# Turning x and the memory with VectorE's 32x32 transposes, and loading them and their weights by quarters of the contraction

## The chip, the core and the metric

The kernel runs on one core of one Trainium2 chip. The metric is the device time of one execution in microseconds (us). TensorE multiplies, ScalarE (ACT) and VectorE (DVE) prepare operands and take results away, GpSimd (POOL) does small jobs and its own transfers, and SyncE (SP) issues most of the transfers into the on-chip memory of 128 partitions.

## The reference

One decoder layer over 256 tokens of width 2048, all in float32. What matters here is its beginning:

```python
proj = x @ w_in                         # x (256, 2048), w_in (2048, 6144)
...                                     # stick-breaking and differential attention on proj
x  = layer_norm(alpha * x + mixed @ w_o)
q  = x @ w_mq
kv = mem @ w_mkv                        # mem (256, 2048), w_mkv (2048, 4096)
...                                     # cross-attention, norm, then the retrieval over 16384 experts
```

Both x and mem come in with tokens as rows. For a product over the 2048 columns (the contraction), TensorE wants the contraction on the partitions, so both have to be turned once.

## The kernel before

Every float32 matrix is used as a sum of two parts, `hi` (rounded) and `lo` (the rest), and every product as hi*hi + hi*lo + lo*hi. The weights stream through a ring of eight slots `raw` of 512 KB (`weight_ring`): one slot holds 256 contraction rows of 512 output columns, and is called a slice here. Eight slices make a panel, two panels a pair, and w_in has six pairs, so slices 0 to 95. For each slice SP issues the load, ScalarE writes `w_hi` (`split_hi`, L1025), VectorE writes `w_lo` (`split_lo`, L1573), and TensorE multiplies and then raises `w_used`. ScalarE may be four slices ahead of TensorE; SP may refill a slot when `lo_ready` says that VectorE has read it, which makes eight slices.

The order on each engine is the order of the code, and the engines meet by semaphores. In the first pair the code is written out, because x arrives at the same time. SP's loads stand in one queue: a quarter of x's columns (`load_x`, `x_landed`), two slices, a quarter of x, two slices, and so on up to slice 7, then slices 8 to 15 as slots come free, then mem in one transfer of 2 MB (L383), then slice 16 and on.

TensorE begins with idle matmuls of zeros (`keep_clock`), then turns the first quarter of x (`turn`, L498, into four banks of its accumulator), and ScalarE and VectorE write p0 (hi) and p4 (lo) of each group of two blocks of 128 columns from there (`copy_turned` L1003, `turned_lo` L1565, which raises `turned_taken`). The product of slice j waits for `turned_taken` of j + 1. The other quarters of x are turned after slices 0, 2 and 4. In the first two pairs a slice is eight matmuls of 512 columns (L540) and eight of 256 (L548); from slice 32 on it is twelve of 512 (L509).

mem is turned in the last panel of w_in, one group of four transposes after each slice, into the places of p0 and p4 that this slice has freed. Then come attention's first products and, when `turned_taken` has reached 16, the first product with mem (L512).

GpSimd meanwhile clears a scratch table in HBM by sixteen transfers of 1 MB, one at each fifth slice (L1409, at `w_used` of 4, 9, 14, ...). ScalarE issues four small loads after slice 7's `split_hi`.

Of the kernel before, what the change touches and what calls it, by code (L numbers as in the profile page):

```python
# [9 lines left out]
F32 = mybir.dt.float32  # L10
F32R = mybir.dt.float32r
U32 = mybir.dt.uint32
ALU = mybir.AluOpType
# [3 lines left out]
P = 128  # L17
# [32 lines left out]
def layer_program(nc, x, mem, w_in, sb_gain, df_lambda, df_gain, w_o, ln1_g, ln1_b, w_mq, w_mkv,  # L50
# [21 lines left out]
    x_rows = x[0].rearrange("(t p) n -> p t n", p=P)  # L72
    mem_rows = mem[0].rearrange("(t p) n -> p t n", p=P)
    out_rows = out[0].rearrange("(t p) n -> p t n", p=P)
# [7 lines left out]
    with ExitStack() as ctx:  # L82
# [64 lines left out]
        gain_bias = [[r[:, n * D:(n + 1) * D] for n in range(2)] for r in (ta, r4)]  # L147
        x_in, mkT, x2 = rows(r5), blocks(r5), rows(r5)
        mem_in, mv, key_scores = rows(r6), rows(r6), rows(r6)

# [199 lines left out]
        HELD = 3  # L350
        QUERY_LOADS = PQ0 * (PS // RAW)

# [4 lines left out]
        def _(sp):  # L357
            def load_x(qs):
                for q in qs:
                    cols = slice(q * BANK, (q + 1) * BANK)  # L360
                    sp.dma_start(x_in[:, :, cols], x_rows[:, :, cols]).then_inc(x_landed[q], 16)

            def load_pair(w, i, pair, first=False):
                for j in range(PS):
                    if not (first and j < RAW):
                        sp.wait_ge(lo_ready, pair * PS + (j + 1 - RAW))
                    cols = w[0][:, bass.ds(i * 2 * BANK + (j // NS) * BANK, BANK)]
# [3 lines left out]
                    if first and j in (1, 3, 5):  # L371
                        load_x([(j + 1) // 2])

            def load_panel(w, q, at):

                for j in range(NS):
                    sp.wait_ge(lo_ready, at * NS + (j + 1 - RAW))
                    src = w[0][:, q * BANK:(q + 1) * BANK].rearrange("(s k p) n -> s p k n", s=NS, p=P)[j]
                    sp.dma_start(raw[j].rearrange("p (k n) -> p k n", k=SK), src).then_inc(w_landed[j], 16)

            load_x([0])
            load_pair(w_in, 0, 0, first=True)
            sp.dma_start(mem_in, mem_rows).then_inc(mem_landed, 16)  # L383
            with sp.Fori(1, IN_PAIRS) as i:
                load_pair(w_in, i, i)
            with sp.Fori(0, MEM_PANELS // 2) as i:
                load_pair(w_mkv, i, i + MKV0)
            load_panel(w_mkv, MEM_PANELS - 1, WO_AT - 1)
            for q in range(NP):
                load_panel(w_o, q, WO_AT + q)  # L390
            load_panel(w_mkv, MEM_PANELS, MV_AT)
            for w, first_pair in ((w_mq, MQ0), (w_mo, MO0)):
# [97 lines left out]
        def _(pe):  # L490
# [110 lines left out]
            def turn_x(q):  # L601
                pe.wait_ge(x_landed[q], 16)
                for g in (2 * q, 2 * q + 1):
                    turn(x_in, g, g)
# [12 lines left out]
            panel("rows", 0, IN_PAIRS - 1, xT, flip=1)  # L617
            pe.wait_ge(mem_landed, 16)
            for j in range(NS):
                slices("rows", [NS + j], IN_PAIRS - 1, xT, 0, 1)  # L620
                if j > 0:
                    turn(mem_in, j - 1, 8 + j - 1)
            turn(mem_in, 7, 15)

# [366 lines left out]
        def _(act):  # L991
# [7 lines left out]
            def copy_turned(dst, nth, groups):  # L999

                for g in groups:
                    act.wait_ge(turned, nth + g + 1)
                    nc.scalar.activation(dst[:, g * 2 * T:(g + 1) * 2 * T], ps[:, 4 + (nth + g) % 4, :],  # L1003
                                         ACT.Copy).then_inc(turned_hi, 1)

            def copy_turned_norm(nth, pair, first=0):

                for g in range(first, 8):
                    act.wait_ge(turned, nth + g + 1)
                    nc.scalar.activation(p1[:, g * 2 * T:(g + 1) * 2 * T], ps[:, 4 + g % 4, :], ACT.Copy)\  # L1010
                        .then_inc(turned_hi, 1)
                    if 2 <= g < 6:
                        split_hi(pair, [g + 2])

            def split_hi(pair, js, start=False):

                for j in js:
                    nth = pair * (PS // RAW) + j // RAW + 1
                    if isinstance(pair, int) and nth > QUERY_LOADS:
                        act.wait_ge(w_landed[j % RAW], QUERY_LOADS * 16 + (nth - QUERY_LOADS) * 64)  # L1020
                    else:
                        act.wait_ge(w_landed[j % RAW], nth * 16)
# [24 lines left out]

            copy_turned(p0, 0, range(2))
            split_hi(0, range(2), start=True)
            copy_turned(p0, 0, range(2, 4))  # L1050
            split_hi(0, range(2, 4), start=True)
            split_hi(0, [4])
            copy_turned(p0, 0, range(4, 6))
            split_hi(0, range(5, 7))
            copy_turned(p0, 0, range(6, 8))
            split_hi(0, [7])
# [21 lines left out]
            for g in range(6):  # L1078
                copy_turned(p0, 8, [g])
                if g < 5:  # L1080
                    split_hi(last, [14 + g])
            copy_turned(p0, 8, [6])
            take("rows", df_v, BANK, last, 1, 0)
            copy_turned(p0, 8, [7])
            split_hi(last, [19])
# [467 lines left out]
        def _(dve):  # L1553
# [14 lines left out]
            def split_lo(pair, js):  # L1568


                for j in js:
                    dve.wait_ge(hi_ready, pair * PS + j + 1)
                    nc.vector.tensor_tensor(w_lo[j % SPLIT], raw[j % RAW], w_hi[j % SPLIT].bitcast(F32),  # L1573
                                            ALU.subtract).then_inc(lo_ready, 1)

            nc.vector.memset(r1[:, 0:P + 256], 0.0).then_inc(idle_tile_set, 1)
# [4 lines left out]
            turned_lo((p0, p4), 0, range(4, 6))  # L1581
            split_lo(0, range(5, 7))
            turned_lo((p0, p4), 0, range(6, 8))
            split_lo(0, [7])
# [30 lines left out]
            with dve.Fori(2, IN_PAIRS - 1) as pair:  # L1615
                split_lo(pair, range(4, 20))
            split_lo(IN_PAIRS - 1, range(4, 8))

# [18 lines left out]
            for g in range(8):  # L1637
                turned_lo((p0, p4), 8, [g])
                if g < 5:
                    split_lo(IN_PAIRS - 1, [14 + g])  # L1640
# [605 lines left out]
```

## Time and profile before

| | us |
|---|---|
| median of 3 runs (lowest, highest) | 2285.22 (2284.69, 2286.28) |
| the profiled execution's own time | 2282.95 |
| its span in the profile | 2281.2 |
| TensorE busy | 2263.7 (99%) |
| VectorE busy | 1715.8 (75%) |
| ScalarE busy | 1116.2 (49%) |

The span is what the instructions cover, and the 1.8 us beside it lie around them. The profiled execution is 2.3 us faster than the median of the runs. Times within the span are counted from its start. A busy share near 100% says that the engine is hardly ever seen waiting, and the views below say where a change of its work would show.

### The profile page before, as it was taken

What the parts mean: (1) busy time and instruction counts of PE and PEld (TensorE: products, weight loads), DVE (VectorE), ACT (ScalarE), POOL (GpSimd) and SP (SyncE); (2) the same over time, 40 slices, a digit from 0 to 9 for tenths busy, and PEclk for the clock granted to TensorE, in tenths of its full rate; (3) what the DMA queues carried; (4) which work ended last, traced back from release to release, by engine and by line L of the source; (5) the groups of instructions that cost most, each with busy time, mean ns of one, the idle gap of its engine ahead of it and who ended that gap; (6) DMA issues with size and microseconds to landing.
All of it is one profiled execution on the core that took longest, in us unless ns stands there. A gap on an engine that the chain in (4) does not pass through costs nothing.

```text
span 2281.2 us, 44834 instructions
## 1 busy us (share of the span) xinstructions
PE 2263.7 (99%) x15667; PEld 2105.9 (92%) x15667; DVE 1715.8 (75%) x2312; ACT 1116.2 (49%) x1477; POOL 623.9 (27%) x443
## 2 busy tenths in 40 slices
PE   9999999999999999999999999999999999999997
PEld 8888899888998899999999999999999998999996
DVE  5544566656644587999999999998688887777767
ACT  4444556543443344545555545554545455445454
POOL 1000100000001027877756666556100000004000
PEclk9999999999999999999999999999999999999999
DMA  9878643576554667888888888888998997779874
GB/s 370 271 267 270 195 145 120 168 268 189 180 183 133 184 172 146 193 195 194 196 195 198 197 194 196 196 196 207 281 338 310 320 314 271 255 269 291 299 235 143
DMA packets 334146, 509.91 MB, mean 224 GB/s; under 512 B 68688, under 2 KB 216400, under 8 KB 326512
## 3 DMA queue, kind: packets, MB, share of 16 engines
q1 hardware_dynamic: 284832, 441.69, 63.4%
q0 software_dynamic: 48528, 66.36, 12.2%
q8 instruction: 52, 0.85, 0.2%
q10 hardware_dynamic: 704, 0.75, 0.1%
q14 instruction: 30, 0.25, 0.0%
HBM read 485.33 MB, written 21.23 MB: 222 GB/s over the span
## 4 chain that ended last, share of the span: by engine, by line
PE 98%; DVE 2%; ACT 0%; issue 0%; DVEq 0%; ACTq 0%
PE ps L838 30%; PE ps L873 19%; PE ps L509 19%; PE ps L512 11%; PE ps L879 10%; PE ps L540 3%; PE ps L548 1%; PE ps L782 1%; PE ps L757 1%; PE ps L571 1%; PE ps L498 0%; PE ps L819 0%; PE ps L595 0%; DVE split_ring L1573 0%; DVE region L1781 0%; PE ps L670 0%
## 5 line engine op out<-in xcount | busy, mean ns | idle before, releaser
L1573 DVE TENSOR_TENSOR split_ring<-weight_ring,split_ring 128x1024 fp32r<-128x1024 f32 x288 | 351.1, 1228 | 282.1 <-ACT split_ring L1025 269.8
L1480 POOL DMA_INDIRECT gates_scratch<-sb_gains x256 | 490.2, 1915 | 241.4 <-ACT sb_gains L1209 123.2
L838 PE MATMUL ps<-parts,u_hi 128*128 128x240 f32 x4096 | 498.7, 274 | 0.0
L873 PE MATMUL ps<-e_pair,v_hi 128*128 128x480 f32 x2016 | 478.5, 378 | 0.5 <-DVE first_out_t L2046 0.5
L838 PEld LDWEIGHTS ps<-parts,u_hi 128*128 128x128 f32 x4096 | 477.2, 190 | 0.0
L1025 ACT ACTIVATE split_ring<-weight_ring 128x1024 fp32r<-128x1024 f32 x288 | 303.0, 1058 | 338.2 <-PE ps L509 219.9
L2038 DVE TENSOR_TENSOR v_lo<-v_raw,v_hi 128x1024 fp32r<-128x1024 f32 x252 | 308.4, 1224 | 167.1 <-ACT v_hi L1296 164.3
L1214 ACT ACTIVATE u_hi<-u_turned 128x1024 fp32r<-128x1024 f32 x256 | 271.9, 1062 | 329.4 <-DVE u_turned L1897 261.5
L1296 ACT ACTIVATE v_hi<-v_raw 128x1024 fp32r<-128x1024 f32 x252 | 267.3, 1061 | 325.9 <-PE ps L879 265.2
L873 PEld LDWEIGHTS ps<-e_pair,v_hi 128*128 128x128 f32 x2016 | 359.8, 188 | 43.9 <-DVE first_out_t L2046 0.9
L1897 DVE STREAM_TRANSPOSE u_turned<-u_raw 128x1024 f32<-128x1024 f32 x256 | 316.2, 1236 | 17.0 <-PE ps L838 12.5
L1903 DVE TENSOR_TENSOR u_lo<-u_turned,u_hi 128x1024 fp32r<-128x1024 f32 x256 | 302.9, 1184 | 0.0
L879 PEld LDWEIGHTS ps<-e_pair,v_lo 128*128 128x128 f32 x2016 | 264.8, 189 | 14.1 <-DVE v_lo L2038 0.4
L838 PE MATMUL ps<-parts,u_lo 128*128 128x240 f32 x2048 | 270.0, 274 | 0.0
L879 PE MATMUL ps<-e_pair,v_lo 128*128 128x240 f32 x2016 | 268.9, 274 | 0.0
L509 PE MATMUL ps<-split_ring,parts_to 128*128 128x512 f32 x1152 | 266.1, 391 | 0.0
L509 PEld LDWEIGHTS ps<-split_ring,parts_to 128*128 128x128 f32 x1152 | 215.0, 188 | 44.3
L838 PEld LDWEIGHTS ps<-parts,u_lo 128*128 128x128 f32 x2048 | 248.5, 190 | 0.0
L512 PE MATMUL ps<-parts,split_ring 128*128 128x256 f32 x1536 | 188.5, 284 | 0.7 <-issue 0.7
L512 PEld LDWEIGHTS ps<-parts,split_ring 128*128 128x128 f32 x1536 | 185.4, 192 | 1.0 <-issue 0.9
L509 PE MATMUL ps<-split_ring,parts 128*128 128x512 f32 x708 | 161.2, 389 | 0.0
L509 PEld LDWEIGHTS ps<-split_ring,parts 128*128 128x128 f32 x708 | 132.8, 188 | 27.8 <-DVE parts L1720 0.3
(272 smaller groups left out, 1666.9 us busy)
## 6 DMA issues: line engine op xcount, KB each, us to landing
u_raw<-in_peer_u_dram SPq DMA_DIRECT2D x1024, 128.0 KB
v_raw<-in_peer_v_dram SPq DMA_DIRECT2D x256, 512.0 KB
weight_ring<-in_w_in_dram SPq DMA_DIRECT2D x96, 512.0 KB
weight_ring<-in_w_mkv_dram SPq DMA_DIRECT2D x64, 512.0 KB
gates_scratch<-temps POOLq DMA_DIRECT2D x16, 1024.0 KB, 7.4
weight_ring<-in_w_o_dram SPq DMA_DIRECT2D x32, 512.0 KB
weight_ring<-in_w_mq_dram SPq DMA_DIRECT2D x32, 512.0 KB
weight_ring<-in_w_mo_dram SPq DMA_DIRECT2D x32, 512.0 KB
```

The source lines that it names most:

```text
L509: m = nc.tensor.matmul(ps[:, b0 + nb, :], a[kk][:, nb * P:(nb + 1) * P], w[:, k * BANK:(k + 1) * BANK], start=first and n == 0, stop=last)
L512: m = nc.tensor.matmul(ps[:, b0 + nb // 2, (nb % 2) * T:(nb % 2 + 1) * T], w[:, k * BANK + nb * P:k * BANK + (nb + 1) * P], a[kk], start=f ...
L838: m = nc.tensor.matmul(ps[:, b, 0:ET], u[:, k * P:(k + 1) * P], x2T[n][kk][:, 0:ET], start=not done and kk == 0 and n == 0, stop=done and ...
L873: return nc.tensor.matmul(ps[:, tile, 0:PAIR], v_hi[slot][:, tile * P:(tile + 1) * P], e_pair[e][:, b * PAIR:(b + 1) * PAIR], start=start, ...
L879: return nc.tensor.matmul(ps[:, tile, 0:ET], v_lo[slot][:, tile * P:(tile + 1) * P], e_pair[e][:, b * PAIR:b * PAIR + ET], start=False, st ...
L1025: nc.scalar.activation(w_hi[j % SPLIT], raw[j % RAW], ACT.Copy).then_inc(hi_ready, 1)
L1214: nc.scalar.activation(u_hi[slot][:, :], u_t[slot][:, :], ACT.Copy).then_inc(u_hi_ready, 1)
L1480: pool.indirect_dma_start(gates_by_one, bass.IndirectOffsetOnAxis(ap=idx_all[:, j:j + 1], axis=0), gate_all[:, j:j + 1], None, compute_op= ...
L1573: nc.vector.tensor_tensor(w_lo[j % SPLIT], raw[j % RAW], w_hi[j % SPLIT].bitcast(F32), ALU.subtract).then_inc(lo_ready, 1)
L1897: nc.vector.transpose(u_t[slot][:, :].rearrange("p (k c r) -> p c k r", k=KB // 2, c=4), u_raw[slot][:, :].rearrange("p (c k s) -> p c k s ...
L1903: nc.vector.tensor_tensor(u_lo[slot][:, :], u_t[slot][:, :], u_hi[slot][:, :].bitcast(F32), ALU.subtract).then_inc(u_lo_ready, 1)
L2038: nc.vector.tensor_tensor(lo[:, :], v_raw[n % 4][:, :], hi[:, :].bitcast(F32), ALU.subtract)\
```

## The change

It has four parts.

1. x and mem are loaded otherwise: partition 32q + i holds, for each group g of 32 tokens, token 32g + i's columns 512q to 512q + 511. x comes in four pieces n of 128 columns of each quarter q, each piece in four transfers (one for each q) of runs of 512 bytes; mem in four transfers of runs of 2 KB.
2. VectorE turns 32x32 blocks (`nc.vector.transpose`) from `x_in` to `x_turned` (for mem into `mem_turned`), so that partition 32q + s holds contraction rows 512q + 32k + s, k from 0 to 15. ScalarE and VectorE take hi and lo from there and not from TensorE's accumulator.
3. The weights that meet x and mem (all of w_in and w_mkv) are loaded in the same order of the contraction: a slice is now four transfers of 128 KB, each to 32 partitions. w_o, w_mq and w_mo are loaded as before.
4. TensorE's 64 transposes are gone, its idle matmuls at the start go from 5 and 2 to 15, and mem's turning stands on VectorE in the last pair of w_in, before the `split_lo` of slices 84 to 87.

```diff
+    x_quarters = x[0].rearrange("(g i) (q c) -> q i g c", i=32, q=4)
+    mem_quarters = mem[0].rearrange("(g i) (q c) -> q i g c", i=32, q=4)
...
-                for q in qs:
-                    cols = slice(q * BANK, (q + 1) * BANK)
-                    sp.dma_start(x_in[:, :, cols], x_rows[:, :, cols]).then_inc(x_landed[q], 16)
+                for n in qs:
+                    cols = slice(n * P, (n + 1) * P)
+                    for q in range(4):
+                        dst = x_in[32 * q:32 * q + 32, :].rearrange("p (g c) -> p g c", g=T // 32)
+                        sp.dma_start(dst[:, :, cols], x_quarters[q][:, :, cols]).then_inc(x_landed[n], 16)
...
+                rows_of = w[0].rearrange("(q k s) n -> q s k n", q=4, k=KB)
...
+                    for q in range(4):
+                        dst = raw[j % RAW][32 * q:32 * q + 32, :].rearrange("p (k n) -> p k n", k=SK)
+                        sp.dma_start(dst, rows_of[q][:, k:k + SK, cols]).then_inc(w_landed[j % RAW], 16)
...
-            sp.dma_start(mem_in, mem_rows).then_inc(mem_landed, 16)
+            for q in range(4):
+                dst = mem_in[32 * q:32 * q + 32, :].rearrange("p (g c) -> p g c", g=T // 32)
+                sp.dma_start(dst, mem_quarters[q]).then_inc(mem_landed, 16)
...
-            keep_clock(7, r1, 5, 256)
+            keep_clock(7, r1, 15, 256)
             pe.wait_ge(consts_ready, 1)
...
-            turn_x(0)
-            keep_clock(7, r1, 2, 256)
             for j in range(NS):
                 pe.wait_ge(turned_taken, j + 1)
                 joined_slices([j], 0, 0)
-                if j in (0, 2, 4):
-                    turn_x(j // 2 + 1)
...
+            def copy_memory(g):
+                act.wait_ge(turned, 16)
+                act.wait_ge(w_used, (2 * IN_PAIRS - 1) * NS + g + 1)
+                nc.scalar.activation(p0[:, g * 2 * T:(g + 1) * 2 * T], mem_turned[:, g * 2 * T:(g + 1) * 2 * T],
+                                     ACT.Copy).then_inc(turned_hi, 1)
...
+            def x_parts(n):
+                by_group = x_in.rearrange("p (g k s) -> p k g s", g=T // 32, k=KB)
+                by_token = x_turned.rearrange("p (k g r) -> p k g r", k=KB, g=T // 32)
+                dve.wait_ge(x_landed[n], 64)
+                nc.vector.transpose(by_token[:, 4 * n:4 * n + 4], by_group[:, 4 * n:4 * n + 4]).then_inc(turned, 2)
+                for g in (2 * n, 2 * n + 1):
+                    part = slice(g * 2 * T, (g + 1) * 2 * T)
+                    dve.wait_ge(turned_hi, g + 1)
+                    nc.vector.tensor_tensor(p4[:, part], x_turned[:, part], p0[:, part].bitcast(F32),
+                                            ALU.subtract).then_inc(turned_taken, 1)
...
-            turned_lo((p0, p4), 0, range(2))
+            x_parts(0)
             split_lo(0, range(2))
-            turned_lo((p0, p4), 0, range(2, 4))
+            x_parts(1)
             split_lo(0, range(2, 5))
...
```

On SP, the start of the program. `region_54` is x's place, `weight_ring` the slices; each row is one transfer or a run of equal ones. Before:

```order
L361 DMA region_54<-in_x_dram 128x2x512
L370 DMA weight_ring<-in_w_in_dram 128x2x512 x2
L361 DMA region_54<-in_x_dram 128x2x512
L370 DMA weight_ring<-in_w_in_dram 128x2x512 x2
L361 DMA region_54<-in_x_dram 128x2x512
```

And with the change:

```order
L367 DMA region_54<-in_x_dram 32x8x128 x4
L378 DMA weight_ring<-in_w_in_dram 32x2x512 x8
L367 DMA region_54<-in_x_dram 32x8x128 x4
L378 DMA weight_ring<-in_w_in_dram 32x2x512 x8
L367 DMA region_54<-in_x_dram 32x8x128 x4
```

The order of the pieces is the same; each of them is four transfers to 32 partitions now, so slice 4's last one is the 32nd transfer where it was the 8th.

On VectorE, the start, with the semaphores that each row waits for. Before:

```order
L1565 TENSOR_TENSOR parts_to_58<-ps,parts_to_58 128x512 [waits turned_hi] x2
L1573 TENSOR_TENSOR split_ring<-weight_ring,split_ring 128x1024 [waits hi_ready] x2
L1565 TENSOR_TENSOR parts_to_58<-ps,parts_to_58 128x512 [waits turned_hi] x2
L1573 TENSOR_TENSOR split_ring<-weight_ring,split_ring 128x1024 [waits hi_ready] x3
L1565 TENSOR_TENSOR parts_to_58<-ps,parts_to_58 128x512 [waits turned_hi] x2
```

And with the change, where `region_53` is the turned x:

```order
L1605 STREAM_TRANSPOSE region_53<-region_54 128x1024 [waits x_landed0]
L1609 TENSOR_TENSOR parts_to_58<-region_53,parts_to_58 128x512 [waits turned_hi] x2
L1597 TENSOR_TENSOR split_ring<-weight_ring,split_ring 128x1024 [waits hi_ready] x2
L1605 STREAM_TRANSPOSE region_53<-region_54 128x1024 [waits x_landed1]
L1609 TENSOR_TENSOR parts_to_58<-region_53,parts_to_58 128x512 [waits turned_hi] x2
L1597 TENSOR_TENSOR split_ring<-weight_ring,split_ring 128x1024 [waits hi_ready] x3
L1605 STREAM_TRANSPOSE region_53<-region_54 128x1024 [waits x_landed2]
```

The third transpose stands behind the `split_lo` of slices 2, 3 and 4, and the wait for slice 4's landing is now in front of it.

On TensorE, around the last panel of w_in. Before, the last two groups of transposes and attention's first products:

```order
L509 MATMUL ps<-split_ring,parts_to_58 128x512 x12
L498 MATMUL ps<-ident,region_55 128x128 x4
L509 MATMUL ps<-split_ring,parts_to_58 128x512 x12
L498 MATMUL ps<-ident,region_55 128x128 x8
L637 MATMUL ps<-region_50,temps 128x256
```

And with the change:

```order
L535 MATMUL ps<-split_ring,parts_to_58 128x512 x192
L648 MATMUL ps<-region_50,temps 128x256
```

The last two panels are 192 matmuls in a row with nothing between them.

## Rows read from the trace of the kernel before

**Rows 1.** The page: busy time by engine, and the chain that ended last, by engine.

```profile
PE 2263.7 (99%) x15667; PEld 2105.9 (92%) x15667; DVE 1715.8 (75%) x2312; ACT 1116.2 (49%) x1477; POOL 623.9 (27%) x443
...
PE 98%; DVE 2%; ACT 0%; issue 0%; DVEq 0%; ACTq 0%
```

**Rows 2.** Timeline, 0 to 40 us: start, duration, engine, line; idle before and its releaser.

```profile
1.42 4.36 PE L595 MATMUL ps<-region 128*128 128x256 f32 x10 [1.42 <-DVE region L1576]
...
5.61 1.06 PE L498 MATMUL ps<-ident,region 128*128 128x128 f32 x8
...
6.50 1.03 PE L595 MATMUL ps<-region 128*128 128x256 f32 x4
...
8.44 2.06 PE L540 MATMUL ps<-parts_to,split_ring 128*128 128x512 f32 x8 [0.91 <-ACT split_ring L1025]
...
15.17 1.06 ACT L1025 ACTIVATE split_ring<-weight_ring 128x1024 fp32r<-128x1024 f32 x1 [0.26 <-DMA weight_ring<-in_w_in_dram]
...
21.43 2.00 PE L540 MATMUL ps<-parts_to,split_ring 128*128 128x512 f32 x8
...
22.29 0.75 POOL L1409 DMA_DIRECT2D gates_scratch<-temps  x1 [17.02 <-PE ps L548]
...
24.22 1.04 PE L498 MATMUL ps<-ident,region 128*128 128x128 f32 x8
...
25.01 2.08 PE L540 MATMUL ps<-parts_to,split_ring 128*128 128x512 f32 x8
...
30.68 2.00 PE L540 MATMUL ps<-parts_to,split_ring 128*128 128x512 f32 x8
...
33.47 2.00 PE L540 MATMUL ps<-parts_to,split_ring 128*128 128x512 f32 x8
```

**Rows 3.** The chain that ended last, in order of time: start, duration, engine.

```profile
100.67 157.79 PE ps L509 x696
258.46 0.44 PE ps L498 x4
...
277.69 0.45 PE ps L498 x4
...
278.65 1.02 ACT region L1031
...
280.94 4.09 PE ps L512 x32
```

**Rows 4.** The page and the grouped lines of 0 to 60 us: busy, mean ns.

```profile
L1897 DVE STREAM_TRANSPOSE u_turned<-u_raw 128x1024 f32<-128x1024 f32 x256 | 316.2, 1236 | 17.0 <-PE ps L838 12.5
...
L1573 DVE TENSOR_TENSOR split_ring<-weight_ring,split_ring 128x1024 fp32r<-128x1024 f32 x21 | 25.3, 1224 | 11.0 <-ACT split_ring L1025 10.4
L1025 ACT ACTIVATE split_ring<-weight_ring 128x1024 fp32r<-128x1024 f32 x21 | 21.9, 1059 | 14.5 <-PE ps L548 13.6 <-issue 0.6 <-DMA weight_ring<-in_w_in_dram 0.3
...
L1565 DVE TENSOR_TENSOR parts_to<-ps,parts_to 128x512 fp32r<-128x512 f32 x8 | 5.2, 686 | 11.6 <-ACT parts_to L1003 11.6
L1003 ACT ACTIVATE parts_to<-ps 128x512 fp32r<-128x512 f32 x8 | 4.3, 595 | 11.9 <-PE ps L498 11.9
```

**Rows 5.** Busy time by stretch; the last three numbers are granted clock, DMA share, GB/s.

```profile
10.00:20.00 10.00, 10.00 (x65) 9.01 (x64) 6.49 (x8) 5.65 (x8) 0.00 (x0) 1.00 1.05 387
840.00:870.00 30.00, 30.00 (x254) 30.00 (x252) 28.35 (x78) 14.23 (x22) 8.95 (x6) 1.00 1.07 269
```

**Rows 6.** Time from issue to landing, of x (L361), mem (L383) and 16 KB pieces (L410), and SP's issues.

```profile
DMA to landing us min/median/max: 4.6/8.4/11.6
...
DMA to landing us min/median/max: 15.8/15.8/15.8
...
28.58 0.47 SPq L383 DMA_DIRECT2D region<-in_mem_dram  x1
...
823.56 3.66 SPq L410 DMA_DIRECT2D x_picked_scratch<-region  x8
```

**Rows 7.** DMA queues: packets, MB, share of 16 engines, in 25-30, 30-35, 872-881 us.

```profile
q0 software_dynamic: 144, 1.05, 50.2%
...
q10 hardware_dynamic: 556, 0.72, 48.3%
...
q1 hardware_dynamic: 1924, 1.94, 77.2%
```

More of the change, by code:

```diff
@@ L147, in layer_program @@
         gain_bias = [[r[:, n * D:(n + 1) * D] for n in range(2)] for r in (ta, r4)]
[L148 to L149 removed]
+        x_in, x_turned = r5[:, :], r4[:, :]
+        mkT, x2 = blocks(r5), rows(r5)
+        mem_in, mem_turned = r6[:, :], r5[:, :]
+        mv, key_scores = rows(r6), rows(r6)
         def slots(r, n, first=0):
@@ L350, in layer_program @@
         HELD = 3
-        QUERY_LOADS = PQ0 * (PS // RAW)
+        QUARTERED = [at < WO_AT or at == MV_AT or at >= 2 * PQ0 for at in range(2 * PQ0 + NP)]
+        LANDED = [sum(64 if four else 16 for four in QUARTERED[:at + 1]) for at in range(2 * PQ0 + NP)]
         block = ctx.enter_context(nc.Block())
@@ L366, in load_pair @@
                         sp.wait_ge(lo_ready, pair * PS + (j + 1 - RAW))
+                    cols, k = bass.ds(i * 2 * BANK + (j // NS) * BANK, BANK), SK * (j % NS)
+                    for q in range(4):
+                        dst = raw[j % RAW][32 * q:32 * q + 32, :].rearrange("p (k n) -> p k n", k=SK)
+                        sp.dma_start(dst, rows_of[q][:, k:k + SK, cols]).then_inc(w_landed[j % RAW], 16)
+                    if first and j in (1, 3, 5):
+                        load_x([(j + 1) // 2])
+            def load_pair(w, i, pair):
+                for j in range(PS):
+                    sp.wait_ge(lo_ready, pair * PS + (j + 1 - RAW))
                     cols = w[0][:, bass.ds(i * 2 * BANK + (j // NS) * BANK, BANK)]
@@ L379, in load_panel, with load_panel_by_quarters @@
                     sp.dma_start(raw[j].rearrange("p (k n) -> p k n", k=SK), src).then_inc(w_landed[j], 16)
+            def load_panel_by_quarters(w, cols, at):
+                rows_of = w[0].rearrange("(q k s) n -> q s k n", q=4, k=KB)
+                for j in range(NS):
+                    sp.wait_ge(lo_ready, at * NS + (j + 1 - RAW))
+                    for q in range(4):
+                        dst = raw[j][32 * q:32 * q + 32, :].rearrange("p (k n) -> p k n", k=SK)
+                        sp.dma_start(dst, rows_of[q][:, SK * j:SK * j + SK, cols]).then_inc(w_landed[j], 16)
             load_x([0])
-            load_pair(w_in, 0, 0, first=True)
-            sp.dma_start(mem_in, mem_rows).then_inc(mem_landed, 16)
+            load_pair_by_quarters(w_in, 0, 0, first=True)
+            for q in range(4):
+                dst = mem_in[32 * q:32 * q + 32, :].rearrange("p (g c) -> p g c", g=T // 32)
+                sp.dma_start(dst, mem_quarters[q]).then_inc(mem_landed, 16)
             with sp.Fori(1, IN_PAIRS) as i:
[L385 to L388, printed above, removed]
+                load_pair_by_quarters(w_in, i, i)
+            with sp.Fori(0, MEM_PANELS) as i:
+                load_panel_by_quarters(w_mkv, bass.ds(i * BANK, BANK), i + 2 * MKV0)
             for q in range(NP):
                 load_panel(w_o, q, WO_AT + q)
-            load_panel(w_mkv, MEM_PANELS, MV_AT)
+            load_panel_by_quarters(w_mkv, slice(MEM_PANELS * BANK, (MEM_PANELS + 1) * BANK), MV_AT)
             for w, first_pair in ((w_mq, MQ0), (w_mo, MO0)):
@@ L617, in _ @@
             panel("rows", 0, IN_PAIRS - 1, xT, flip=1)
[L618 to L623, printed above, removed]
+            panel("rows", 1, IN_PAIRS - 1, xT, flip=1)
             def memory_slices(first, end):
@@ L1616, in _ @@
                 split_lo(pair, range(4, 20))
-            split_lo(IN_PAIRS - 1, range(4, 8))
+            dve.wait_ge(mem_landed, 64)
+            dve.wait_ge(turned, 8)
+            for n in range(4):
+                src = mem_in[:, n * 2 * BANK:(n + 1) * 2 * BANK].rearrange("p (g k s) -> p k g s", g=2, k=KB)
+                dst = mem_turned.rearrange("p (k g r) -> p k g r", k=KB, g=T // 32)[:, :, 2 * n:2 * n + 2, :]
+                m = nc.vector.transpose(dst, src)
+                split_lo(IN_PAIRS - 1, [4 + n])
+            m.then_inc(turned, 8)
             dve.wait_ge(proj_taken, 10 + CREDIT)
```

44 lines of the change are left out of this document (22 added, 22 removed).

## The prediction

> **What bounds the kernel now.** I read the busy times and the chain first. TensorE is busy 99% of the span and 98% of the chain that ended last lies on it [rows 1], so the time is TensorE's work plus the few places where it waits. What leaves TensorE's queue shortens the span, unless something new makes it wait. Both happen in the first 60 us and around 258 to 281 us, so I read the timeline and the chain there, and then the stretches of the DMA engines, because the change touches every transfer of that time.
>
> In the timeline of the start the reader sees three things [rows 2]. A slice takes 2.79 us (33.47 - 30.68). Eight transposes take 0.79 (25.01 - 24.22). And ScalarE once waits for a slice's landing, at 15.17, slice 4's, 6.3 us before TensorE begins that slice at 21.43. The DMA engines are full (share 1.05 at 387 GB/s from 10 to 20 us [rows 5]): the loads are fast enough, with slack in single microseconds. Of the profiled execution I take durations; its 2282.95 us is 2.3 below the median, and I add the sum of the changes to the median, 2285.2.
>
> **What leaves TensorE's queue.** x's quarters 1 to 3: 3 x 0.79 = 2.4 us. Quarter 0 is turned while TensorE has nothing else to do. mem: with a group of four transposes a slice takes (277.69 - 258.46)/6 = 3.205 us, without it 12 x 157.79/696 = 2.72 [rows 3], so six groups give 2.9. The last two groups stand after the last slice. From there (277.69) to mem's first product at 280.94 it takes 3.25 us by way of ScalarE's taking of the panel (L1031, from 278.65), a copy and a subtraction. Without the transposes that taking can begin some 0.9 us earlier, and TensorE's own work up to there is shorter by eight transposes, 0.88, so 0.9. Together **3.8 us for mem**, if VectorE is ready. It is: per slice it has 1.22 us of `split_lo` in 2.72, the four transposes of 1.24 each [rows 4] fit in four such gaps, and mem has been in since 28.58 + 15.8 = 44.4 [rows 6].
>
> **The first slice.** The idle matmuls are two passes each. [...] I go by durations here. Fifteen matmuls are 30 passes: nine at 0.427, 21 at 0.217, from 1.42 to 9.8. Slice 0 can then begin at 10.0, where it began at 8.44: **+1.6**. Is x there by then? Its first piece landed at 0.83 + 4.6 = 5.4. SP issues 8 transfers in 3.66 us, 0.46 each, a slice in 1.83 [rows 6]; the fourth of x's transfers goes out at 2.2, and 16 KB pieces are seen to land after 2.3 us at the median. So I keep 5.4. Then transpose 1.24, two copies 1.2, slice 0's hi 1.06 [rows 4], with hand-overs 9.1. The idle matmuls set this start, not the data.
>
> **What a quarter load costs.** Before 769 us the trace has no load to 32 partitions. w_pq is loaded in that way, and from 840 to 870 us, with the DMA engines full (1.07), 269 GB/s are moved, where whole loads reach 387 [rows 5]. 512 KB take 1.95 us so, and 1.36 as before; SP's issues alone would be 1.83. [...] I take 1.95, the row of the same form. For mem's 2 MB this gives 7.8. For x's pieces the runs are 512 bytes. The nearest is the load of u by runs of 1 KB: 1.94 MB in 9 us at 77.2% is 279 GB/s, no worse than 2 KB runs; in packets it is 277 per us [rows 7]. If bytes set the pace, a piece of x takes 1.95; if packets did, its 1024 would take 3.7. I take 1.95, since halving 2 KB to 1 KB cost nothing, and keep 3.7 for the range.
>
> [...]
>
> **Slices 1 to 8.** At 1.95 a piece, slice 4 is the eighth and lands at 5.4 + 7 x 1.95 = 19.1 (before about 15.2). VectorE reaches the third transpose only behind slice 4's lo: hi 1.06, lo 1.22, transpose 1.24, copy 0.6, subtraction 0.69, with hand-overs 5.0 us [rows 4]. Slice 4 begins at 24.1, where TensorE would be free at 10.0 + 4 x 2.79 = 21.2. Slice 6 lands at 24.9 and by the same five steps begins at 29.9 (TensorE is free at 29.7). Slice 8 begins at 35.5 instead of 33.47: **+2.0**, in which the 2.4 saved and the 1.6 lost are contained. Slice 2 doesn't wait: its piece of x lands at 11.3, and the steps end before 15.6.
>
> **Slice 16.** It is behind mem in SP's queue. Before, up to mem's landing, the DMA engines did 20 pieces of 1.36 (27.1), mem (5.0 at about 420 GB/s), two clearings of 1.05 MB (2.6 each at 0.4 MB per us) and the small loads (48.3% of 5 us, 2.4) [rows 7]: 39.7 us, and mem landed at 44.4, so 4.7 go to the start and the landing. Slice 16 followed at about 46, and TensorE began it at 33.47 + 8 x 2.79 = 55.8, so nothing waited. Now: 21 pieces of 1.95 (41.0), mem 7.8, clearings 5.2, small loads 2.4, start 4.7, in all 61.1. Slice 16's hi is there 1.1 later, at 62.2, and TensorE is there at 35.5 + 22.3 = 57.8: a wait of 4.4. A third clearing is issued when slice 13 is done, near 52.5, and the first one ran in the window of 25 to 30 us though issued at 22.29, so it would hit mem's end and cost up to 2.6 more; less, if pieces run nearer to the issue pace of 1.83 (21 x 0.12 = 2.5). I set the wait at **4.4 to 7.0 less up to 2.5**, and take 5.6. Behind slice 16 a slice comes every 1.95 + 2.6/5 = 2.5 us against 2.72 to 2.79 on TensorE, so nothing more is lost, and w_mkv's slices leave more room.
>
> **Sum:** +2.0 (slice 8) + 5.6 (slice 16) - 3.8 (mem) = **+3.8**, 2289.0 us. That is under 0.2% (4.6 us), about what a measurement of this kernel can tell from no change.
>
> **Rivals.**
> - *Quarter loads run at SP's pace or better, and no slice waits for mem.* For it: the loads of w_pq from 769 us on show no wait of TensorE. Against: 269 GB/s at a full share. Slice 4 then lands at 5.4 + 7 x 1.83 = 18.2 and begins at 23.2, slice 8 at 34.5 to 35; +1.3 on average, with mem's 3.8 a time of **2283** (-2.5).
> - *x's short runs go by packets (slower).* Its pieces take 3.7 instead of 1.95, 1.75 more. Three of them stand up to slice 4, which lands at 24.3 and begins at 29.3; four stand up to slice 6, which begins at 36.9. Slice 8 begins at 42.5, +9.0. Slice 16 is 7.0 later too and waits the same 5.6. In all +14.6 - 3.8: **2296**. It decides against the forecast from a price of 2.15 a piece on, since four pieces of 0.2 more are the 0.8 that is missing to 0.2%. If TensorE's clock fell in such a wait, nine passes at 0.427 instead of 0.217 would cost 1.9 more; waits of 0.91 [rows 2] did not lower it.
> - *The quarters cost nothing at the start* and slice 4 doesn't wait: 1.6 - 2.4 - 3.8 = -4.6, **2280.6**. Against it stand the five steps behind slice 4's lo.
> [...]
>
> **How the numbers follow.** Forecast 0.49 (own range 2284 to 2292; 0.28 within 0.2%, 0.21 above), issue pace 0.27 (within), short runs 0.17 (slower), nothing at the start 0.04 (faster), half rate 0.03 (slower). Faster 0.04, within 0.2% 0.55, slower 0.41. The range leaves out half rate, the fastest case and the upper tail of the short runs: 2282.5 to 2297.
>
> **What would show it.** In the changed trace: slice 0 near 10.0 (the idle matmuls end just before it); a wait of TensorE near 21 to 24 us, released through VectorE's subtraction of x's third piece; DMA share full and 260 to 285 GB/s up to 60 us; one wait of 3 to 7 us near 58, released by ScalarE's hi of slice 16, behind mem; none between 70 and 250 us; mem's first product 0.9 us closer to the last slice. The prediction is wrong if the rate before 60 us is above 330 GB/s, if x's pieces take over 2.4 us, or if w_in's later slices wait at all.

## The result, and the profile after

The changed kernel takes **2297.68 us** (median of 6 runs, 2296.41 to 2298.71), the kernel before 2285.31 in runs beside it (2284.69 to 2286.49): a ratio of 1.0055 (95% interval 1.0044 to 1.0065), 12.4 us slower. The prediction was 2289.0 with a range from 2282.5 to 2297, so the time lies 0.7 above the range. The profiled execution of the changed kernel has a span of 2295.2 us, 14.0 above the 2281.2 of before. That is 1.6 more than the medians differ by, because this execution is 0.7 below its median and that of before 2.3.

On the page of the changed kernel TensorE's own work has not grown (2263.7 before [rows 1]):

```profile
PE 2264.0 (99%) x15619; PEld 2105.2 (92%) x15619; DVE 1724.6 (75%) x2320; ACT 1117.1 (49%) x1477; POOL 635.1 (28%) x443
```

So the 14 us are waits. The view of TensorE's waits of the changed kernel gives total, number and longest, in us:

```profile
PE ps L566 <- ACT split_ring L1049: 9.4, 2, 8.8
PE ps L566 <- DVE parts_to L1609: 4.7, 1, 4.7
PE ps L621 <- DVE region L1612: 1.4, 1, 1.4
```

The third is the start of the program, as before. The other two are the two waits that the prediction named, both longer than it said. Where they stand, the timeline of the changed kernel shows (start, duration, engine, line; in brackets the idle time before and its releaser):

```profile
10.19 2.19 PE L566 MATMUL ps<-parts_to,split_ring 128*128 128x512 f32 x8
...
17.65 1.06 ACT L1049 ACTIVATE split_ring<-weight_ring 128x1024 fp32r<-128x1024 f32 x1 [1.07 <-DMA weight_ring<-in_w_in_dram]
...
22.29 1.06 ACT L1049 ACTIVATE split_ring<-weight_ring 128x1024 fp32r<-128x1024 f32 x1 [3.58 <-DMA weight_ring<-in_w_in_dram]
...
23.38 1.23 DVE L1597 TENSOR_TENSOR split_ring<-weight_ring,split_ring 128x1024 fp32r<-128x1024 f32 x1 [3.41 <-ACT split_ring L1049]
24.52 1.24 DVE L1605 STREAM_TRANSPOSE region<-region 128x1024 f32<-128x1024 f32 x1
...
26.45 1.29 DVE L1609 TENSOR_TENSOR parts_to<-region,parts_to 128x512 fp32r<-128x512 f32 x2 [0.69 <-ACT parts_to L1021]
...
27.20 3.47 PE L566 MATMUL ps<-parts_to,split_ring 128*128 128x512 f32 x8 [4.65 <-DVE parts_to L1609]
...
38.80 1.06 ACT L1049 ACTIVATE split_ring<-weight_ring 128x1024 fp32r<-128x1024 f32 x1 [1.13 <-DMA weight_ring<-in_w_in_dram]
...
39.84 2.00 PE L566 MATMUL ps<-parts_to,split_ring 128*128 128x512 f32 x8
...
41.03 1.06 ACT L1049 ACTIVATE split_ring<-weight_ring 128x1024 fp32r<-128x1024 f32 x1 [1.18 <-DMA weight_ring<-in_w_in_dram]
...
56.12 1.06 ACT L1049 ACTIVATE split_ring<-weight_ring 128x1024 fp32r<-128x1024 f32 x1 [1.21 <-DMA weight_ring<-in_w_in_dram]
...
69.98 1.06 ACT L1049 ACTIVATE split_ring<-weight_ring 128x1024 fp32r<-128x1024 f32 x1 [12.81 <-DMA weight_ring<-in_w_in_dram]
...
71.18 3.63 PE L566 MATMUL ps<-parts_to,split_ring 128*128 128x512 f32 x8 [8.83 <-ACT split_ring L1049]
```

Read it by ScalarE's `split_hi` (L1049). Where that row ends its bracket with a DMA, its start is the slice's landing. Slice 3 is there at 17.65, slice 4 at 22.29, slice 15 at 56.12, and slice 16, the first one behind mem, only at 69.98. Slice 4's chain is the one forecast: hi, `split_lo`, transpose, copy, subtraction, in 4.9 us from 22.29 to 27.20. TensorE starts slice 4 at 27.20 (21.43 before [rows 2]), slice 8 at 39.84 (33.47), slice 16 at 71.18 (55.82 in the trace of before).

The busy times by stretch (granted clock, DMA share and GB/s are the last three numbers) show the loads' rate, and TensorE's granted clock behind the two waits:

```profile
10.00:20.00 10.00, 9.40 (x53) 8.12 (x52) 7.17 (x7) 4.22 (x5) 0.00 (x0) 1.00 1.14 227
...
25.00:30.00 5.00, 2.80 (x7) 2.23 (x8) 3.28 (x4) 2.93 (x4) 0.00 (x0) 0.68 1.11 241
...
60.00:80.00 20.00, 11.17 (x54) 9.44 (x53) 6.18 (x8) 6.30 (x7) 0.00 (x0) 0.74 1.07 260
100.00:160.00 60.00, 60.00 (x292) 50.68 (x291) 27.72 (x24) 25.15 (x24) 2.13 (x4) 1.00 1.06 309
```

From 10 to 20 us the DMA engines are as full as before and move 227 GB/s instead of 387 [rows 5]. From 72 us to the end of `w_in`'s last panel at 291 us TensorE doesn't wait. The chain that ended last shows what stands at the two ends of that stretch:

```profile
117.67 174.12 PE ps L535 x768
291.79 0.02 issue
...
291.92 0.81 issue
292.73 0.63 ACT parts_to L1028
...
293.39 0.70 DVE parts_to L1683
...
294.13 5.89 PE ps L538 x47
```

The loop that began at 100.67 [rows 3] begins at 117.67: +17.0. mem's first product, at 280.94 before [rows 3], stands at 294.13: +13.2. So the start lost 17.0, mem's part gave back 3.8, and the last 0.8 lie between there and the end, where profiles of kernels on this change differ among themselves by more than that (see the last experiments).

### The profile page after: what moved, and what is told of

It reads as the page before. It is cut to its first block, busy times and chain, and to the rows that moved or that the text cites. A ratio compares the mean times of both kernels' runs of the same rounds, so it can differ in the third digit from the quotient of the medians.

```text
span 2295.2 us, 46096 instructions
## 1 busy us (share of the span) xinstructions
PE 2264.0 (99%) x15619; PEld 2105.2 (92%) x15619; DVE 1724.6 (75%) x2320; ACT 1117.1 (49%) x1477; POOL 635.1 (28%) x443
## 4 chain that ended last, share of the span: by engine, by line
PE 94%; SPq 2%; DVE 2%; DMA 1%; issue 0%; ACT 0%; DVEq 0%; ACTq 0%
PE ps L849 30%; PE ps L884 18%; PE ps L535 18%; PE ps L538 11%; PE ps L890 10%; PE ps L566 1%; SPq L378 1%; DMA weight_ring<-in_w_in_dram 1%; PE ps L574 1%; PE ps L793 1%; PE ps L768 1%; PE ps L597 1%; DMA v_raw<-in_peer_v_dram 0%; SPq L410 0%; PE ps L830 0%
## 5 line engine op out<-in xcount | busy, mean ns | idle before, releaser
L1504 POOL DMA_INDIRECT gates_scratch<-sb_gains x256 | 501.2, 1958 | 233.3 <-ACT sb_gains L1233 110.8
L1049 ACT ACTIVATE split_ring<-weight_ring 128x1024 fp32r<-128x1024 f32 x288 | 303.3, 1058 | 355.7 <-PE ps L535 217.2
L535 PE MATMUL ps<-split_ring,parts_to 128*128 128x512 f32 x1152 | 264.4, 390 | 0.0
L535 PEld LDWEIGHTS ps<-split_ring,parts_to 128*128 128x128 f32 x1152 | 215.4, 188 | 44.5
L535 PE MATMUL ps<-split_ring,parts 128*128 128x512 f32 x708 | 161.2, 389 | 0.0
L535 PEld LDWEIGHTS ps<-split_ring,parts 128*128 128x128 f32 x708 | 132.8, 188 | 27.8 <-DVE parts L1766 0.3
```

The source lines that it names most:

```text
L535: m = nc.tensor.matmul(ps[:, b0 + nb, :], a[kk][:, nb * P:(nb + 1) * P], w[:, k * BANK:(k + 1) * BANK], start=first and n == 0, stop=last)
L1504: pool.indirect_dma_start(gates_by_one, bass.IndirectOffsetOnAxis(ap=idx_all[:, j:j + 1], axis=0), gate_all[:, j:j + 1], None, compute_op= ...
```

## The experiments

All ratios are to the kernel before, run beside the experiment on the same chip; its medians there were 2284.94 (the first four), 2284.98 (the next three) and 2285.24 us (the last three).

### Only the memory part

x, `w_in` and their transposes are those of before; mem and `w_mkv` are as in the changed kernel. The core of the edit:

```diff
             load_x([0])
             load_pair(w_in, 0, 0, first=True)
-            sp.dma_start(mem_in, mem_rows).then_inc(mem_landed, 16)
+            for q in range(4):
+                dst = mem_in[32 * q:32 * q + 32, :].rearrange("p (g c) -> p g c", g=T // 32)
+                sp.dma_start(dst, mem_quarters[q]).then_inc(mem_landed, 16)
...
-                slices("rows", [NS + j], IN_PAIRS - 1, xT, 0, 1)
-                if j > 0:
-                    turn(mem_in, j - 1, 8 + j - 1)
-            turn(mem_in, 7, 15)
+            panel("rows", 1, IN_PAIRS - 1, xT, flip=1)
```

> The kernel before, with the memory's part of the change alone: mem in four quarter transfers, VectorE's transposes of it, w_mkv by quarters; x and w_in as before. My theory (the loss is the slow loads to 32 partitions in the first 60 us, the turning itself is a gain): 3.8 us less at mem's first product, nothing given back, since slice 16 was 9 us early and mem's slower load takes 3 to 7 of it; ratio 0.9983, 2281.5 us. Rival (quarter loads or VectorE's extra work cost something in the later stages too): no gain, or slower than before by some us, with waits of TensorE between 250 and 600 us.

Measured: 2281.91 us, ratio 0.9989 (0.998 to 0.9998). No slice waits behind mem: slices that land whole leave room for mem's 2 MB by quarters (slice 16 landed at 53.09, and TensorE took it at 56.67). In its profile the start of slice 0 happened to come 0.84 late (9.28 against 8.44), and mem's first product stands at 277.99, 2.95 before that of the kernel before. Together 3.8, as forecast. The memory part is a small gain, 3.0 us by the medians.

### Only `w_in` by quarters, adjacent or strided partitions

Two kernels. Both leave the kernel before as it is, except that each of `w_in`'s slices is four transfers instead of one. The same rows of the weights come to the same partitions, in 2 KB runs; the two differ in which 32 partitions one transfer fills. The first writes partitions 0 to 31, 32 to 63 and so on, the second every fourth partition. The first against the kernel before, and then the second against the first:

```diff
-                    sp.dma_start(dst, src).then_inc(w_landed[j % RAW], 16)
+                        src = cols.rearrange("(s k q p) n -> s q p k n", s=NS, k=SK, q=4)[j % NS]
+                        for q in range(4):
+                            dst = raw[j % RAW][32 * q:32 * q + 32, :].rearrange("p (k n) -> p k n", k=SK)
+                            sp.dma_start(dst, src[q]).then_inc(w_landed[j % RAW], 16)
```

```diff
-                        src = cols.rearrange("(s k q p) n -> s q p k n", s=NS, k=SK, q=4)[j % NS]
+                        src = cols.rearrange("(s k p q) n -> s q p k n", s=NS, k=SK, q=4)[j % NS]
...
-                            dst = raw[j % RAW][32 * q:32 * q + 32, :].rearrange("p (k n) -> p k n", k=SK)
+                            dst = raw[j % RAW][q::4, :].rearrange("p (k n) -> p k n", k=SK)
```

> The kernel before, with each 512 KB slice of w_in loaded by four transfers to partitions 0-31, 32-63, 64-95 and 96-127, the same rows to the same places; x and mem as before. [...] Rival (the loss was x's short runs): a slice stays near 1.4 to 1.8 us and the time within 1 us of before.

> As the run before it, but transfer q takes partitions q, q+4, q+8 and so on: again four transfers of 32 partitions, 64 runs of 2 KB each, the same bytes to the same places. [...] Rival (it is the number or size of the transfers): 2.2 us a slice and the same time as the contiguous quarters.

Measured for adjacent partitions: 2294.65 us, ratio 1.0046 (1.0031 to 1.0062), +9.7. TensorE's waits and the stretch of 10 to 20 us of that kernel:

```profile
PE ps L547 <- ACT split_ring L1031: 7.1, 2, 5.9
...
PE ps L547 <- DVE parts_to L1571: 1.3, 2, 1.1
```

```profile
10.00:20.00 10.00, 10.00 (x64) 8.84 (x64) 5.36 (x6) 4.27 (x5) 0.00 (x0) 1.00 1.07 252
```

The quarter form of one weight brings most of the loss, with x loaded and turned as before and mem in one transfer: the loop that began at 100.67 before begins at 111.19, +10.5, where the changed kernel has +17.0. The wait of 5.9 is slice 16's again, and slice 4 waits 1.1.

Measured for every fourth partition: 2341.87 us, ratio 1.0254 (1.0238 to 1.0269), 47.2 us above the same loads to adjacent partitions. Its stretches, and SP's issues of the `w_in` transfers (number: shortest, median, longest in ns):

```profile
10.00:20.00 10.00, 9.91 (x64) 8.76 (x62) 5.01 (x6) 4.38 (x6) 0.00 (x0) 1.00 0.85 276
160.00:200.00 40.00, 32.74 (x134) 24.19 (x133) 13.82 (x12) 13.62 (x13) 1.06 (x2) 1.00 0.66 206
```

```profile
L373 SPq DMA_DIRECT2D weight_ring<-in_w_in_dram x384: 599/602/1964, 1.3 to 324.4; - x192
```

In the changed kernel the same view reads:

```profile
L378 SPq DMA_DIRECT2D weight_ring<-in_w_in_dram x384: 314/317/3637, 2.8 to 263.2; - x192
```

A transfer to every fourth partition takes SP 602 ns to issue, about twice the 317 of one to adjacent partitions. With SP's other work a transfer is issued every 0.79 us (166.87, 167.66, 168.44 and so on in its chain), four in 3.1, and TensorE uses a slice in 2.7; the DMA engines stand idle for a third of the time (share 0.66). So the kernel's time says nothing on the partitions. The work of the DMA engines for a byte may. 16 engines times the share, divided by the rate, is 16 x 1.05 / 387 GB/s = 43 ns of an engine for each KB in the kernel before [rows 5], 16 x 1.07 / 252 = 68 with adjacent partitions and 16 x 0.85 / 276 = 49 with every fourth. The number and size of the transfers are the same, and most of the extra work is gone in this stretch. That points to the partitions which a transfer writes, but doesn't show it, because SP's longer issue also kept the engines less full (share 0.85 against 1.07). From 160 to 200 us, where the engines aren't quite full with adjacent partitions either, the kernel with these has

```profile
160.00:200.00 40.00, 40.00 (x178) 33.12 (x177) 17.16 (x14) 17.37 (x17) 1.60 (x3) 1.00 0.98 291
```

and the same count gives 54 ns, against 51 with every fourth partition and 48 before (0.82 at 271 GB/s): the extra work of adjacent partitions is small there, so it may hang on how full the engines are as well.

### mem's load later

The changed kernel with mem's four transfers behind the fourth pair of `w_in` in SP's queue:

```diff
             load_pair_by_quarters(w_in, 0, 0, first=True)
+            with sp.Fori(1, 4) as i:
+                load_pair_by_quarters(w_in, i, i)
             for q in range(4):
...
-            with sp.Fori(1, IN_PAIRS) as i:
+            with sp.Fori(4, IN_PAIRS) as i:
                 load_pair_by_quarters(w_in, i, i)
```

> The changed kernel, with mem's four transfers issued after pair 3 of w_in instead of before slice 16. Theory: the 8.8 us wait at slice 16 was mem's load standing ahead of it; without it slice 16 lands near 58, TensorE doesn't wait and keeps its clock, so 15.4 + 1.6 - 9.2 = 7.8 us less than the changed kernel, 2290 us, ratio 1.002. Rival (the transfers of this stage are short of rate altogether): the wait moves to where mem stands now, near 180 us, and less than 3 us are won.

Measured: 2287.67 us, ratio 1.0013 (1.0004 to 1.0023). 10.0 us of the 12.4 are back. The expectation was 7.8, since it left 9.2 us of loss at the start; 6.6 are left (the loop at L537 begins at 107.26 instead of 100.67). Of the two waits one is left:

```profile
PE ps L568 <- DVE parts_to L1611: 4.2, 1, 4.2
```

Slice 16 lands at 57.58 and doesn't wait, so its wait needs mem's load in front of it. (It needs the slower slices too: before, and in the first experiment, mem stood in front and nothing waited.) mem itself is not used before some 270 us, and its load, put where the ring has filled, delays nothing: between 60 and 280 us TensorE doesn't wait.

### The four quarters in another order

The changed kernel with the order 0, 2, 1, 3 for the quarters of x, `w_in` and `w_mkv` (and the loads of `w_pq`), the same transfers otherwise:

```diff
-                    for q in range(4):
+                    for q in (0, 2, 1, 3):
```

> The changed kernel, with the four transfers of each slice and of each piece of x issued in the order 0, 2, 1, 3 instead of 0, 1, 2, 3; nothing else. [...]

Measured: 2293.14 us, ratio 1.0035 (1.0022 to 1.0048), 4.5 us less than the changed kernel; the slowest of its runs (2294.09) is faster than the fastest of the changed kernel (2296.41). Its waits and its stretch:

```profile
PE ps L566 <- ACT split_ring L1049: 4.6, 1, 4.6
PE ps L566 <- DVE parts_to L1609: 2.7, 1, 2.7
```

```profile
10.00:20.00 10.00, 10.00 (x57) 8.76 (x56) 6.27 (x7) 4.06 (x6) 0.00 (x0) 1.00 1.08 261
```

261 GB/s instead of 227 is one profile of each. Three more profiles below have the order 0, 1, 2, 3 in this stretch and show 233, 231 and 250 GB/s (mem later, TensorE kept busy, the earlier turning alone), and two more have 0, 2, 1, 3 and show 263 and 259. The last of the first group is this:

```profile
10.00:20.00 10.00, 10.00 (x56) 8.68 (x55) 7.42 (x7) 4.16 (x6) 0.00 (x0) 1.00 1.12 250
```

The rate of a stretch also depends on how many of x's short runs fall into it (in the changed kernel a piece of x takes some 2.4 us and a slice 2.23), so the landings say more. From the turning of x's first piece to slice 4's landing, seven pieces, it took 15.97, 16.33 and 16.05 us with the old order (the changed kernel, mem later, TensorE kept busy), and 14.79 and 14.66 with the new one: 9% faster. Behind slice 7, where no more of x comes, most slices land 2.1 to 2.3 us apart in the old order and 1.8 to 1.9 in the new. One exception stands: in the profile of the earlier turning alone the slices behind slice 16 come every 1.86 us in the old order.

Nothing but the order differs, and from slice to slice it wins more than the 9%; these runs don't show why.

### Only the memory part, `w_mkv` in whole slices

As the first experiment, but `w_mkv` comes in one transfer a slice; partition p holds 16 rows in a row, and VectorE's transposes read mem with a stride of 16 columns instead of one.

```diff
+                rows_of = w[0].rearrange("(p k) n -> p k n", k=KB)
...
+                    dst = raw[j].rearrange("p (k n) -> p k n", k=SK)
+                    sp.dma_start(dst, rows_of[:, SK * j:SK * j + SK, cols]).then_inc(w_landed[j], 16)
```

> The kernel before with the memory's part of the change alone, as the first run, but w_mkv loaded whole: partition p holds rows 16p to 16p + 15, one transfer of 128 partitions for each slice, and VectorE's transposes of mem read with a stride of 16 elements. Theory: quarter loads of w_mkv were hidden, so this is as fast as the first run, 3 us below before (ratio 0.9985), unless the strided reads make a transpose much longer than 1.25 us; up to 2.7 us each stays hidden. Rival (quarter loads cost in attention's stage): another 1 us or more below the first run.

Measured: 2282.45 us, ratio 0.999 (0.9981 to 0.9999), not to be told from the first experiment. At that place the quarters' price is covered. In its profile slice 0 starts on time, and mem's first product stands at 277.16, 3.8 before that of the kernel before. The transposes with the stride are slower, four of them in 7.8 us (the grouped lines; busy time and mean ns), but VectorE has that time:

```profile
L1634 DVE STREAM_TRANSPOSE region<-region 128x1024 f32<-128x1024 f32 x4 | 7.8, 1944 | 0.0
```

### TensorE kept busy in the two waits

The changed kernel with idle matmuls of the identity matrix, 20 ahead of slice 4's wait and 38 ahead of slice 16's; they write where nothing is read.

```diff
+                    if (pair, j) == (1, 0):
+                        for _ in range(38):
+                            nc.tensor.matmul(ps[:, 0, 0:P], ident[:, :], ident[:, :], start=True, stop=True)
```

> The changed kernel, with 20 idle matmuls of TensorE before slice 4's wait for x and 38 before slice 16's wait for its weights, so that it is at work while it waits. If the granted clock of 0.5 after the two waits cost what the slices of 27 and 71 us show (3.5 and 3.6 us for eight matmuls instead of 2.0), the clock stays up and 3.0 us come back: 2294.6 us. Rival: the clock's fall costs nothing on the path, since the next slice's data are late anyway (slice 5's weights landed at 24.5 and slice 17's at 72.2): less than 1 us.

Measured: 2297.51 us, ratio 1.0052 (1.0038 to 1.0065), 0.2 less than the changed kernel, where 3.0 were expected. The granted clock stays at 1.00 from 60 to 80 us, and the first eight matmuls of slice 4 take 2.12 instead of 3.47 us. The timeline shows where that goes:

```profile
26.16 2.12 PE L569 MATMUL ps<-parts_to,split_ring 128*128 128x512 f32 x8 [0.16 <-DVE parts_to L1615]
...
33.67 2.11 PE L569 MATMUL ps<-parts_to,split_ring 128*128 128x512 f32 x8 [1.65 <-DVE parts_to L1615]
...
71.65 2.11 PE L569 MATMUL ps<-parts_to,split_ring 128*128 128x512 f32 x8 [1.01 <-ACT split_ring L1055]
```

Slice 6 now waits 1.65 us for x's fourth piece, where the slow clock had bridged that time before. Slice 16 is another matter. From its start to the loop at L535 it is 45.0 us here (71.65 to 116.61) and 46.5 in the changed kernel (71.18 to 117.67). So by the profiles the clock's fall costs 1.5 us on the path behind slice 16, and nothing behind slice 4, not the 3 that the longer matmuls add up to. mem's first product stands 1.05 earlier (293.08), because slice 16 landed 0.6 later here. In the medians, whose difference is 0.2, none of this can be seen.

### Both repairs, and the turning of x earlier

Three kernels: order 0, 2, 1, 3 and mem later together; the same with the turning and copying of x's third and fourth pieces ahead of the splits of slices 4 and 6, so that VectorE can turn a piece before its slice has landed; and this last edit alone, on the changed kernel.

```diff
             x_parts(1)
-            split_lo(0, range(2, 5))
+            split_lo(0, range(2, 4))
             x_parts(2)
-            split_lo(0, range(5, 7))
+            split_lo(0, range(4, 6))
             x_parts(3)
-            split_lo(0, [7])
+            split_lo(0, range(6, 8))
```

> The changed kernel with both: transfers in the order 0, 2, 1, 3 and mem's transfers after pair 3. Theory: the wait at slice 16 is gone as with mem later alone, and slice 4 waits 2 us less as with the order alone, so 2 us below mem later alone: 2285.5 us, ratio 1.000. Rival (both won the same microseconds, those of slice 16): 2287.7 us, as mem later alone.

> As the run before it, and the third and fourth turning of x on VectorE (and the copies on ScalarE) stand ahead of the splits of slices 4 and 6 instead of behind them. Theory: slice 4's start waits for its own hi and no longer for lo, transpose, copy and subtraction, 2 to 3 us less at slices 4 and 6: 2283 us, ratio 0.999. Rival (x's third piece is itself too late): less than 1 us.

> The changed kernel with the earlier turning of x alone; the order of the transfers and mem's place as in the changed kernel. Theory: slice 4 begins near 23.7 instead of 27.2 and slice 8 3.5 us earlier, and nearly all of it is lost again at slice 16, whose landing near 70 us is set by the transfers ahead of it: 0 to 1 us less than the changed kernel, 2297 us. Rival (the waits add up): 3.5 us less, 2294 us.

Measured: 2284.78 (ratio 0.9999, 0.999 to 1.0008), 2283.02 (0.9988, 0.9979 to 0.9997) and 2298.54 (1.0057, 1.0042 to 1.0072). The two repairs bring the change back to the time of before, and with the earlier turning it is slightly faster than before, by the same ratio as the memory part alone (0.9988 and 0.9989): even repaired, x's part wins nothing that these runs can tell. The earlier turning on top of the repairs shows in the medians (1.8 us), but hardly in the profiles, where mem's first product stands at 281.50 and 281.33. In the first of them slice 4 still waits, in the second several slices wait a little:

```profile
PE ps L568 <- DVE parts_to L1611: 3.5, 1, 3.5
```

```profile
PE ps L568 <- ACT split_ring L1051: 4.3, 5, 1.9
```

The same edit without the other two gives nothing (0.9 us above the changed kernel, within the scatter of both), as expected. Its timeline:

```profile
21.99 2.09 PE L566 MATMUL ps<-parts_to,split_ring 128*128 128x512 f32 x8 [0.55 <-ACT split_ring L1049]
...
36.08 2.00 PE L566 MATMUL ps<-parts_to,split_ring 128*128 128x512 f32 x8
...
68.80 3.75 PE L566 MATMUL ps<-parts_to,split_ring 128*128 128x512 f32 x8 [8.90 <-ACT split_ring L1049]
```

Slice 4 begins 5.2 us earlier than in the changed kernel (27.20 - 21.99), slice 8 3.8, slice 16, which still waits 8.9 us for its landing, 2.4, and the loop at 117.67 there begins here at 116.02, 1.65 earlier. Not all of this is the edit: x's first piece was turned at 5.17 here and at 6.32 there, and slice 4's weights, which the edit doesn't touch, were there 1.5 earlier, by 20.8. mem's first product is 1.65 earlier too (292.48). What is behind it takes 2.3 us longer in this profile (2295.9 - 292.48 = 2003.4 against 2001.1), and that part of the program is the same in both kernels; among the seven profiles of the changed kernel and of the kernels built on it, it lay between 2000.2 and 2003.9. A microsecond or two of one profile ahead of that point can't be followed into the medians.

## Why the prediction was wrong

**Right in mechanism.** Slice 0 began at 10.19 (10.0 forecast). The 0.427 and 0.217 us of the idle passes ahead of it are estimates; the changed kernel's trace shows nine passes from 1.40 to 5.20 us, 0.42 each, and 21 from 5.40 to 10.10, 0.22 each, at a granted clock of 1.00 in both stretches. The first wait came through VectorE's subtraction of x's third piece, 4.9 us behind slice 4's landing (5.0). One wait stood at slice 16, released by ScalarE's hi, behind mem, and delaying mem's load removed it. None came between 72 and 291 us. A small one at slice 2 (0.6) was not forecast. mem's part gave 3.8 us (3.8), in the changed kernel and alone.

**The step that failed is "What a quarter load costs".** It took 1.95 us for 512 KB in that form, from the 269 GB/s of w_pq at 840 to 870 us [rows 5], and the same for x's short runs. Measured were 2.23 us from slice to slice where nothing else lands between (38.80 to 41.03), 235 GB/s. From 17.65 to 22.29 came one piece of x and one slice, 4.64 us, which leaves 2.4 for the piece. With `w_in` alone by quarters a slice took 2.15. Both prices lie between the pace of the issues (1.83) and the 3.7 that was kept for x's pieces, but seven pieces in a row multiply the error before slice 4, and 21 do before slice 16. The prediction named both signs itself: x's pieces at 2.4, and a rival deciding from 2.15 a piece on; it weighed the rival by packets alone, when the weights' pieces were off as well. A second term failed at slice 16: the third clearing, which the sum left to the upper end of the wait, did run there (issued at 57.06). No run shows the half rate, which has a chance of 0.03 in the prediction: quarters in the order 0, 1, 2, 3 moved 227 to 252 GB/s from 10 to 20 us, 0.59 to 0.65 of the 387 of before.

What follows from it, term by term:
- *Slice 4 lands* at 22.29, not 19.1: x's first piece came about 0.9 later (VectorE began it at 6.32), and seven pieces of about 2.3 instead of 1.95 are the rest. The 0.9 belongs to this profile: in the six others of kernels built on the change VectorE began at 5.15 to 5.47, as forecast. *Slice 8* is then +6.4 instead of +2.0, with 1.5 of it from slice 4's eight matmuls at the lower clock (3.47 instead of 2.00).
- *Slice 16 lands* at 69.98, not between 61 and 64. 4.8 us were lost up to slice 15 (56.12 against 51.3 by the same sum); from there 13.9 us went by where the sum has 9.75 for mem and slice 16, or 12.4 with the third clearing. Less 2.2 for the slice and 2.6 for the clearing, mem took some 9 instead of 7.8. TensorE was there at 62.4, not 57.8. So the *wait* is 8.8 instead of 5.6, and 1.6 more at the lower clock follow.
- *Sum:* +6.4 (slice 8), +8.8 (slice 16), +1.6 (clock) are 16.8 of the 17.0 seen at 117.67; less 3.8 for mem, and 0.8 that lies later, 14.0 in the span.

**The clock** stood in the prediction only as an aside, 1.9 us under a rival. It fell in both waits, and by the matmuls' durations took 3.1 us; the profile with idle matmuls shows that only the 1.5 behind slice 16 end in the path.

**What the sum doesn't say** is which loss can be won back alone. Slice 16's landing is set by the transfers ahead of it, not by TensorE, so time won at slice 4 is waited away there: the earlier turning alone won nothing. The other way round it works: with mem's load moved, slice 16's 8.8 us of wait and 1.6 of clock came back (10.0 by the medians). What then remains above the kernel before, 2.7 us, is slice 8's 6.4 less mem's 3.8.

**What is open.** Why the engines work longer on the quarters was not found. Two signs point to the partitions that a transfer writes: the 49 against 68 ns per KB, read with the engines unequally full (shares 0.85 and 1.07), and the faster loads by the order (14.7 to 14.8 us instead of 16.0 to 16.3 for seven pieces). No run splits the rate between partitions, row length and transfer size, and none shows strided partitions without the longer issue. Why w_pq's quarters moved 269 GB/s, 64 ns per KB by the count above, and those of the start 227, 80, is open too. x's 512-byte runs are a part of it (2.4 us a piece against 2.2 for a slice), but the slices alone were also slower than that rate, and in one profile they fell to 1.86 us each with no change to the transfers; what sets their pace was not found.

## What to carry to other kernels

Price a new form of transfer in the stretch where the DMA engines are already full, and multiply it by the transfers that stand in line ahead of the first consumer that waits: an error of 0.2 to 0.3 us a piece was 2.3 us of slice 4's landing, and with mem's load some 5 of the 9 us by which slice 16 was late. Look for the large load that can be late (mem here) and keep it behind the small ones that can't, before working on anything upstream of them: as long as it stood there in this kernel, what was won on TensorE ahead of it was lost in front of it. A change of several parts is worth splitting by where slack lies; VectorE's transposes paid for mem, whose load is far ahead of its use, and not for x, whose pieces TensorE takes as they land.

## What the runs showed of the hardware

- The issue of a transfer on SP takes 602 ns (median of 384) when it writes every fourth partition, and 317 when it writes 32 adjacent ones of the same size, 128 KB.
- The order of transfers to four blocks of 32 partitions alone, 0, 2, 1, 3 instead of 0, 1, 2, 3, brought seven pieces in 14.7 to 14.8 us instead of 16.0 to 16.3, with the DMA engines full in both (shares 1.14 in the changed kernel and 1.08 with the new order, from 10 to 20 us).
- VectorE's 32x32 transpose of 128x1024 float32 takes 1.24 us from adjacent columns and 1.94 from every 16th.
- Eight matmuls of 512 columns took 2.73 to 3.78 us behind waits of 2.7 to 8.9 us, at a lower granted clock for a part of it (0.50 from 27.2 to 30.0 us and 1.00 from 30.5 us in the changed kernel), where waits of 0.6 to 1.9 us left them at 2.1.
